# Opening three key tiles side by side, squares summed in trees, the last weight unit in column halves, two low parts earlier

### What is the reference?

```python
xn = rms_norm(h, attn_norm_w[l])
z  = xn @ w_in[l]                       # 1024 -> q | k | v | GLU value | GLU gate | memory q | gates
q = rms_norm(zq, q_norm_w); k = rms_norm(zk, k_norm_w)      # per head of 128
A = dilated_window_attention(q, k, v, bias, window, dilation)   # 3 groups of 4 heads
C = pointwise(silu(layer_norm(causal_depthwise_conv(val * sigmoid(gate)))))
M = memory_cross_attention(zx_q, mem, ...)
h = h + (g_A * P_A(A) + g_C * P_C(C) + g_M * P_M(M)) @ w_out[l]
hn = rms_norm(h, ffn_norm_w[l])
a, gt = split(causal_depthwise_conv(hn @ w_up[l], ffn_conv_w[l], ffn_conv_b[l]))
h = h + (silu(gt) * a) @ w_down[l]
```

### Which lines change?

- The first three token tiles are taken side by side. Their columns arrive as four pieces (`x_first`, 384 KB each: 256 features of all three tiles), each followed by its weight unit; the first unit comes in two halves, one of them over ScalarE's queue. The third tile uses PSUM bank 0, the fourth bank 1. High and low parts are made piece by piece and block by block.
- Warm-up products go from 24 to 15. The fourth x tile stands first in slot 1 of the ring, the fifth and sixth tile a slot sooner; key tiles are turned and copied in a changed order; rows are loaded in the order of the new ring.
- Two sums of eight blocks of squares (`own_sum`, `h_sum`) are made by three adds of halves, not by one reduction.
- The first step of V has the low parts of its units made among the maxima of the scores.
- ScalarE signals each block of `conv_up`, and VectorE begins after two of four.
- The last down-projection unit is done in two halves of 256 columns, each added and stored by itself; the residual of one half is added beforehand.

The diff, cut to its core:

```diff
@@ -262,7 +262,7 @@
             else:
-                xs.append(Unit("x", st.tile, 0 if st.it < 4 else st.it - 2, st.it, st.it))
+                xs.append(Unit("x", st.tile, 0 if st.it < 4 else 1 if st.it == 4 else 3 if st.it == 5 else st.it - 2, st.it, st.it))
                 rows.append(Unit("row", st.tile, st.it, st.it + 1, st.it))
...
@@ -271,8 +271,9 @@
             for u in units + splits + xs + rows}
-    for n, u in enumerate((xs[0], splits[0], xs[1])):
+    for n, u in enumerate((*xs[:3], splits[0])):
         rank[id(u)] = (0, 0, 0, n)
+    rank[id(xs[3])] = (1, 0, 0, 0)
     ring = sorted(units + splits + xs + rows, key=lambda u: rank[id(u)])
...
@@ -403,6 +407,8 @@
     PAIRS = [st for st in steps if "pair" in st.jobs]
+    FIRST = K_STEPS[:3]
+    X_FIFTH = X_TILE["x", K_STEPS[4].tile]
     for n, st in enumerate(PAIRS):
...
@@ -716,6 +725,19 @@
 
+        def load_first(sp):
+            for i, e in enumerate(FIRST[0].units):
+                sp.dma_start(first_x[:, i].rearrange("p t k c -> p (t k c)"), x_first[i]).then_inc(first_loaded[i], 16)
+                if i:
+                    load_entry(sp, e)
+                else:
+                    sp.dma_start(homes[e.home][:, 1], w_units[e.place][:, CW:2 * CW]).then_inc(w_loaded[e.home], 16)
+
+        def load_first_act(act):
+            e = FIRST[0].units[0]
+            act.dma_start(norm_w[:], norms).then_inc(norms_loaded, 16)
+            act.dma_start(homes[e.home][:, 0], w_units[e.place][:, 0:CW]).then_inc(first_weight_loaded, 16)
+
         def raw_of(e):
...
@@ -769,8 +791,58 @@
 
+        def start_tile_ready(eng, start, last, i, n):
+            if i < KT // UNIT_K - 1:
+                eng.wait_ge(start, 4 * i + (2 + n if n else 1))
+            else:
+                eng.wait_ge(last, n + 1)
+
+        def start_weight_ready(eng, start, last, i, kk):
+            if kk:
+                eng.wait_ge(last, i + 1)
+            else:
+                eng.wait_ge(start, 4 * i + (2 if i < KT // UNIT_K - 1 else 1))
+
+        def first_raw(i, n):
+            return first_x[:, i, n].rearrange("p k c -> p (k c)")
+
+        def first_part(st, part, i):
+            return tile_parts("x", st.tile)[part][:, i * UNIT_K:(i + 1) * UNIT_K].rearrange("p k c -> p (k c)")
+
+        def start_act(act):
+            last = KT // UNIT_K - 1
+            for i, e in enumerate(FIRST[0].units):
+                act.wait_ge(first_loaded[i], 16)
+                for n, st in enumerate(FIRST):
+                    nc.scalar.copy(first_part(st, 0, i), first_raw(i, n)).then_inc(start_hi if i < last else xt_hi, 1)
+                    if n != 1:
+                        kk = n // 2
+                        if i == 0 and kk == 0:
+                            act.wait_ge(first_weight_loaded, 16)
+                            act.wait_ge(norms_loaded, 16)
+                        else:
+                            wait_entry(act, e)
+                        c = N_ATT + i * UNIT_K + kk
+                        nc.scalar.activation(whi[:, e.m, kk], raw_of(e)[:, kk], ACT.Copy,
+                                             scale=norm_w[:, c:c + 1]).then_inc(w_hi if kk else start_hi, 1)
+
+        def start_dve(dve):
+            last = KT // UNIT_K - 1
+            for i, e in enumerate(FIRST[0].units):
+                for n, st in enumerate(FIRST):
+                    start_tile_ready(dve, start_hi, xt_hi, i, n)
+                    nc.vector.tensor_tensor(first_part(st, 1, i), first_raw(i, n), first_part(st, 0, i).bitcast(F32),
+                                            ALU.subtract).then_inc(start_lo if i < last else xt_lo, 1)
+                    if n != 1:
+                        kk = n // 2
+                        start_weight_ready(dve, start_hi, w_hi, i, kk)
+                        c = N_ATT + i * UNIT_K + kk
+                        nc.vector.scalar_tensor_tensor(wlo[:, e.m, kk], raw_of(e)[:, kk], norm_w[:, c:c + 1],
+                                                       whi[:, e.m, kk].bitcast(F32), ALU.mult, ALU.subtract
+                                                       ).then_inc(w_lo if kk else start_lo, 1)
+
         def low_on_pool(e):
-            return e.what == "x" and e.m > 2
+            return e.what == "x" and e.m > 4
 
...
@@ -785,6 +857,7 @@
         def pairs_pe(pe):
+            wait_banks(pe, 1)
             pe.wait_ge(ones_set, 1)
...
@@ -943,7 +1016,7 @@
         P_DVE_0, P_DVE_1, P_DVE_2, P_DVE_3 = 1, 5, 9, 12
-        WARM = 24
+        WARM = 15
         state = dict(tok=0, turn=0, eps=0)
...
@@ -951,42 +1024,29 @@
 
-        def first_low_pe(pe, st, i):
-            e, hi = st.units[i], tile_parts("x", st.tile)[0]
-            pe.wait_ge(w_lo, e.m + 1)
-            for kk in range(UNIT_K):
-                mm = nc.tensor.matmul(psum[:, st.bank, :], hi[:, i * UNIT_K + kk], wlo[:, e.m, kk], start=False,
-                                      stop=i == len(st.units) - 1 and kk == UNIT_K - 1, skip_group_check=True)
-            if i == len(st.units) - 1:
-                mm.then_inc(tok_done, 1)
-
-        def first_pe(pe, both):
-            for n, st in enumerate(both):
-                st.bank = 4 + n
-            for i, e in enumerate(both[0].units):
-                for st in both:
-                    hi, lo = tile_parts("x", st.tile)
-                    dst = psum[:, st.bank, :]
-                    x = X_TILE["x", st.tile].m
-                    pe.wait_ge(xt_hi, x + 1)
-                    pe.wait_ge(w_hi, e.m + 1)
-                    for kk in range(UNIT_K):
-                        nc.tensor.matmul(dst, hi[:, i * UNIT_K + kk], whi[:, e.m, kk], start=i == 0 and kk == 0, stop=False,
-                                         skip_group_check=True)
-                    pe.wait_ge(xt_lo, x + 1)
-                    for kk in range(UNIT_K):
-                        nc.tensor.matmul(dst, lo[:, i * UNIT_K + kk], whi[:, e.m, kk], start=False, stop=False, skip_group_check=True)
-                    if i == 0:
-                        first_low_pe(pe, st, i)
-                if i:
-                    for st in both:
-                        first_low_pe(pe, st, i)
-            for st in both:
+        def first_pe(pe):
+            for st, st.bank in zip(FIRST, (4, 5, 0)):
                 frees([st.bank], (k_scaled, st.i + 1))
+            for i, e in enumerate(FIRST[0].units):
+                for kk in range(UNIT_K):
+                    k = i * UNIT_K + kk
+                    start_weight_ready(pe, start_hi, w_hi, i, kk)
+                    for n, st in enumerate(FIRST):
+                        hi, lo = tile_parts("x", st.tile)
+                        start_tile_ready(pe, start_hi, xt_hi, i, n)
+                        nc.tensor.matmul(psum[:, st.bank, :], hi[:, k], whi[:, e.m, kk], start=k == 0, stop=False, skip_group_check=True)
+                        start_tile_ready(pe, start_lo, xt_lo, i, n)
+                        nc.tensor.matmul(psum[:, st.bank, :], lo[:, k], whi[:, e.m, kk], start=False, stop=False, skip_group_check=True)
+                    start_weight_ready(pe, start_lo, w_lo, i, kk)
+                    for st in FIRST:
+                        mm = nc.tensor.matmul(psum[:, st.bank, :], tile_parts("x", st.tile)[0][:, k], wlo[:, e.m, kk], start=False,
+                                              stop=k == KT - 1, skip_group_check=True)
+                        if k == KT - 1:
+                            mm.then_inc(tok_done, 1)
 
         def tokens_pe(pe, st):
-            if st.it == PAIR_IT + 2:
-                bank = 0
+            if st.it == FIRST[-1].it + 1:
+                bank = 1
             else:
...
@@ -1006,7 +1066,7 @@
                     pair_pe(pe, st)
-                if i == 1 and feature(st.it - 1, "q"):
+                if i == 2 and feature(st.it - 1, "q"):
                     q_pe_sums(pe, steps[st.it - 1])
...
@@ -1016,12 +1076,12 @@
                     if i == 0:
+                        lines_pe(pe)
+                    elif i == 3:
+                        lines_pe_turn(pe)
                         pairs_pe(pe)
-                        lines_pe(pe)
-                    elif i == 2:
-                        lines_pe_turn(pe)
                 for n, prev in enumerate(turned_in(st.it)):
-                    if i == (2 if st.it == PAIR_IT + 2 else 0 if st.it == PAIR_IT + 3 and n == 0 else 3):
+                    if i == (2 if st.it in (PAIR_IT + 3, PAIR_IT + 4) and n == 0 else 3):
                         k_pe_turn(pe, prev)
...
@@ -1052,7 +1112,11 @@
             dve.wait_ge(own_norm, OWN_SQUARED)
-            nc.vector.tensor_reduce(own_sum[:], own_sq[:].rearrange("p k r -> p r k"), AX.X, ALU.add).then_inc(own_norm, 1)
+            nc.vector.tensor_tensor(own_sq[:, 0:4], own_sq[:, 0:4], own_sq[:, 4:8], ALU.add).then_inc(own_norm, 1)
+            dve.wait_ge(own_norm, OWN_HALVED)
```

(124 more changed lines are left out.)

### Where does the old version spend its time?

How to read it: one execution, slowest core, us unless ns; L and a number is a source line. 1 busy time by engine, 2 the same in 40 slices (tenths; PEclk the granted TensorE clock), 3 DMA queues, 4 the chain that set the end, 5 groups by cost and what they waited for, 6 DMA issues and landing times.

```text
span 446.2 us, 7848 instructions; the slowest of 8 cores (443.5 to 446.2 us)
## 1 busy us (share of the span) xinstructions
PE 435.7 (98%) x3128; PEld 394.9 (88%) x3128; DVE 241.3 (54%) x510; ACT 191.7 (43%) x352; POOL 61.6 (14%) x92
## 2 busy tenths in 40 slices
PE   6999999999999999999999999999999999999996
PEld 6777867999869878999999989889999999999995
DVE  2635384425842899188991902163247755555444
ACT  4575782334423583487114111482025644343341
POOL 1076531622315300000000002000000000000000
PEclk9899999999999999999999999999999999999999
DMA  7999944519626499646799995969999999996001
GB/s 197 315 312 271 288 136 130 161 38 363 189 106 231 148 303 344 214 130 199 251 332 313 323 324 185 319 221 303 319 321 336 336 324 313 355 331 223 2 2 47
DMA packets 32769, 106.62 MB, mean 239 GB/s; under 512 B 5547, under 2 KB 6971, under 8 KB 32699
## 3 DMA queue, kind: packets, MB, share of 16 engines
q1 hardware_dynamic: 31580, 101.92, 70.3%
q10 hardware_dynamic: 1152, 4.19, 3.1%
HBM read 105.53 MB, written 0.55 MB: 238 GB/s over the span
## 4 chain that ended last, share of the span: by engine, by line
PE 69%; DVE 9%; issue 9%; DMA 5%; POOL 5%; ACT 2%; SPq 0%; POOLq 0%; ACTq 0%; DVEq 0%
PE psum L1176 39%; PE psum L894 6%; PE psum L896 5%; PE psum L895 5%; PE psum L1542 5%; DMA raw<-x_tiles 4%; PE psum L1583 3%; DVE wlo L747 2%; POOL k_rstd L1092 2%; DMA raw<-w_units 2%; POOL s_att L2095 1%; DVE neg_max L1346 1%; PE psum L820 1%; POOL k_ms L1088 1%; DVE q_rstd L1251 1%
## 5 line engine op out<-in xcount | busy, mean ns | idle before, releaser
L1176 PE MATMUL psum<-own,raw 128*128 128x130 f32 (+1 forms) x768 | 92.4, 279 | 0.0
L1176 PEld LDWEIGHTS psum<-own,raw 128*128 128x128 f32 x768 | 90.4, 191 | 0.6 <-issue 0.4
L1176 PEld LDWEIGHTS psum<-hn,raw 128*128 128x128 f32 x640 | 72.8, 191 | 1.3 <-issue 0.7
L1176 PE MATMUL psum<-hn,raw 128*128 128x130 f32 x640 | 73.0, 275 | 0.5 <-DVE hn L1828 0.5
L894 PE MATMUL psum<-wlo,x_hi 128*128 128x512 f32 x120 | 49.0, 408 | 0.9 <-DVE wlo L747 0.9
L896 PE MATMUL psum<-whi,x_lo 128*128 128x512 f32 x120 | 47.0, 391 | 0.0
L895 PE MATMUL psum<-whi,x_hi 128*128 128x512 f32 x120 | 46.9, 390 | 0.0
L1864 DVE SCALAR_TENSOR_TENSOR conv_up<-psum,vecs,conv_up 128x128 f32<-128x128 f32 x88 | 24.8, 345 | 36.9 <-ACT conv_up L1853 36.5
L747 DVE SCALAR_TENSOR_TENSOR wlo<-raw,norm_w,whi 128x512 fp32r<-128x512 f32 x48 | 33.4, 750 | 8.9 <-ACT whi L736 8.9
L736 ACT ACTIVATE whi<-raw,norm_w 128x512 fp32r<-128x512 f32 x48 | 31.2, 721 | 4.2 <-DMA raw<-w_units 3.9
L1622 DVE SCALAR_TENSOR_TENSOR conv_sum<-u,vecs,conv_sum 128x130 f32<-128x130 f32 x120 | 32.3, 347 | 0.0
(11 more groups left out here) (266 smaller groups left out, 668.0 us busy)
## 6 DMA issues: line engine op xcount, KB each, us to landing
raw<-w_units SPq DMA_DIRECT2D x166, 512.0 KB, 9.5
raw<-x_tiles SPq DMA_DIRECT2D x8, 512.0 KB, 15.1
raw<-x_rows SPq DMA_DIRECT2D x8, 512.0 KB, 15.7
x_class<-x_classes ACTq DMA_DIRECT2D x8, 512.0 KB, 13.0
s_att<-bias_lines SPq DMA_DIRECT2D x24, 64.0 KB
raw<-mem_rows SPq DMA_DIRECT2D x2, 512.0 KB, 7.6
raw<-mem_tiles SPq DMA_DIRECT2D x2, 512.0 KB, 4.0
own<-x_own SPq DMA_DIRECT2D x1, 640.0 KB, 17.0
```

The source lines that it names most:

```text
L1176: mm = nc.tensor.matmul(block(st.pair, f, 0, st.rows, st.rows), raw_of(e)[:, kk, f * P:(f + 1) * P], rhs[:, k, 0:st.rows], start=k == 0 an ...
```

### How fast was the old version?

| | before |
|---|---|
| time, median of 3 runs | 447.69 us (447.61 to 447.88) |
| the profiled execution's own time | 448.06 us |
| its span on the slowest core | 446.2 us (443.5 to 446.2 over the cores) |
| TensorE matmuls busy | 435.7 us, 98% |
| VectorE busy | 241.3 us, 54% |
| ScalarE busy | 191.7 us, 43% |
| GpSimd busy | 61.6 us, 14% |
| moved by DMA | 106.62 MB, 239 GB/s on average |

### What did the forecast say?

TensorE, busy 98% of the span, was taken as the bound. Gains of 1.8 us (opening), 1.1 us (middle) and 0.9 us (end) made 3.8 us, less 0.3 us for new waits: 447.7 - 3.5 = 444.2 us, range 442.6 to 446.2 us.

### What happened to the run time?

Change in run time: -1.5%.

The changed kernel takes 441.71 us (median of 4 runs, 441.06 to 443.16), the kernel before 447.78 us (447.61 to 449.32, 4 runs, the three of the table and a fourth). The ratio is 0.9847, with a 95% interval of 0.9826 to 0.9869: 1.5% faster, or 6.1 us.

The account below looks back on a forecast made before the run.

Parts of the forecast that it names:

- TensorE bounds the kernel throughout: Whole span: TensorE is busy 98% of it, so only idle or slow TensorE time can be won.
- The start: first real matmul from 10.32 to 8.1 us: Opening: 650 KB instead of 1,024 KB needed first saves 1.2 us, smaller high parts about 1 us more.
- The smaller high part: Opening, before the first real matmul: smaller high parts were to save about 1 us.
- the 256 KB left out of the first transfer: Opening: part of needing about 650 KB, not 1,024 KB, before the first matmul, 1.2 us less at 312 GB/s.
- The 72 matmuls need 16.5 us at full clock, and feeding by pieces costs 0.4 us: Opening, first three tiles: with the slow clock's 1.7 us, done at 26.7 us instead of about 28.5 us, gaining 1.8 us.
- the slow clock costs the same 1.7 us, as TensorE idles before it just as now: Opening: the loss to a slow TensorE clock was taken as unchanged by the edit, 1.7 us.
- the 11.0 us reckoned from the clock: Opening before the change: 48 matmuls took 12.7 us at granted clock 0.87, so 11.0 us at full clock.
- The middle: 1.1 us from the waits for V's low parts and pair_ss, less 0.3 us for new waits: Between the ends: waits of 0.9 and 0.5 us mostly go; three tiles asking for norms at once cost 0.3 us.
- The end: 0.3 us for g_lo, 0.35 us for the shorter add, 0.25 us for a shorter store: Last unit: g_lo wait goes, last add falls from 0.69 to some 0.35 us, last store halves; together 0.9 us.
- The strongest way to end slower (late rows and x tiles under saturated DMA engines): Opening: late rows and x tiles delay norms and PSUM banks; stalls of 5 us or so bring 449 us.

### Why was the prediction wrong?

What moved the time is a row of small waits between the opening and the end, and a start that came sooner: none of them is above 1.4 us in the median core, and together they are 5.5 us. The main cause of the measured outcome is that the parts behind the opening took about 3 us off TensorE's idle time: put back one by one they cost 0.89 us (own_sum by one reduction), 1.2 us (V's low parts behind the halo) and 0.74 us (the last unit whole), 2.8 us, and the kernel before with these parts alone was 3.7 us shorter in the median of its four cores at full clock, about 0.7 us of it a wait that lies ahead of their first instruction. The sooner start is 1.4 us, the later q sums 0.6 us, and about 0.7 us more lie between the first real matmul and the first query step, where a wait for GpSimd went that is told below. The forecast had about 1.7 us, net, for everything behind the opening, where these terms are 4.1 us.

- **TensorE bounds the kernel throughout, so only idle or slow TensorE time can be won.** Right. From the turning of the probabilities to the total of h_sum, where there was no idle time to take, 164.0 us stayed 164.0 us, though three adds took the place of a 2.06 us reduction on VectorE there.
- **The start: first real matmul from 10.32 to 8.1 us.** Right in size: median 8.34 us, 7.80 us on the core that had been read. The reason given was half wrong. The smaller high part counts (a whole unit took ScalarE two activations, 1.34 us, where now one of 0.72 us is enough), but the 256 KB left out of the first transfer counted nothing: with the unit whole on SyncE's queue the first matmul came at 7.55 us. And 10.32 us was one core's; the median core began at 9.74 us, so the usual gain was 1.4 us. On three of the eight cores (0, 2 and 6) the product had waited for nothing but the last of the 24 warm-up products; with 24 of them in the changed kernel it came 0.4 us later in the median, but the first query step at most 0.4 us later.
- **The 72 matmuls need 16.5 us at full clock, and feeding by pieces costs 0.4 us.** Right: 16.9 to 17.0 us on all seven cores at full clock (24.95 - 8.05 on core 0).
- **"the slow clock costs the same 1.7 us, as TensorE idles before it just as now".** This step failed. The fall is no constant of the kernel. Before, two of eight cores had it (3 and 7, clock 0.50 to 0.73 from 10 to 14 us), and six ran the opening at 1.0; after, it was core 2 alone in two of four executions, and no core in the other two. The executions took 443.16 and 442.31 us with it, and 441.10 and 441.06 us without. Its size was about right where it came: core 2 took 18.5 us for the 72 matmuls, the others 16.9 to 17.0 us. Before it was smaller than the forecast had worked out, as the six cores at full clock took 11.5 to 12.3 us for their first 48 matmuls and not the 11.0 us reckoned from the clock, against 12.6 and 12.7 us with the fall. Nor is it all of the miss, as the executions with a fall lie below 444.2 us too. The idle time ahead of the work bears on it and does not settle it. Core 2 idled 1.7 us and fell, core 1 idled 2.2 us in the same execution and did not:

```profile
8.32 0.50 PE L1037 MATMUL psum<-whi,x_hi 128*128 128x512 f32 x1 [2.23 <-ACT whi L826]
10.00:12.00 2.00, 2.00 (x10) 1.65 (x9) 1.11 (x3) 1.14 (x3) 0.00 (x0) 1.00 1.07 327
```

In the eight profiled executions of this case, of 64 cores, the nine whose clock fell had idled 1.56 to 2.84 us between the warm-up and the first real matmul; six others had idled 1.60 to 2.40 us and kept their clock, and so did all 49 that had idled for 1.55 us or less. The Trainium skill, "TensorE: Matmul & The Clock Gate", section "What's actually happening", says that the window by which the chip judges TensorE is free-running and does not reset when a kernel starts; that is in agreement with a fall that changes from core to core and run to run, and no run here shows the window itself.
- **The middle: 1.1 us from the waits for V's low parts and pair_ss, less 0.3 us for new waits.** This step failed most: 0.8 us were forecast, and 2.7 us are shown by putting parts back one by one. The mechanism was right and the size was not, as waits were left out that stood in the list read from core 3 of the kernel before:

```profile
PE psum L1116 <- DVE k_normed L1098: 1.1, 4, 0.6
PE psum L1236 <- ACT k_t L1139: 0.4, 1, 0.4
PE psum L1045 <- issue: 0.3, 1, 0.3
```

V's low parts gave 1.2 us, not 0.9 (put back alone, the stretch grew from 28.25 to 29.4 us). own_sum in three adds instead of one reduction of 2.5 us gave 0.89 us that the sum did not have at all: the 0.3 us at its total, booked as issue, and 0.6 us for k_normed behind it. Asking for the sums of q's squares one weight unit later gave 0.61 us; the wait for k_t that it took away is booked as 0.4 us. The wait for pair_ss, 0.5 us, was counted, but it stood on core 3 alone. The turning of the second key tile waited 0.1 to 0.8 us for k_normed before, another amount on each core, and on no core after. On core 5, with 0.79 us, GpSimd first made the low part of the fourth token tile (2.40 us, begun at 25.77 us when the tile had landed), and only then the norm of the second key tile. The change gives the low parts of the fourth and fifth tile to VectorE, and GpSimd goes from one norm to the next; that this move alone takes the wait away is argued from the rows, and was not tried by itself. No new wait of note came: 0.3 us had been set against it.
- **The end: 0.3 us for g_lo, 0.35 us for the shorter add, 0.25 us for a shorter store.** The sum of the first two was about right, 0.65 us forecast and 0.74 us measured by putting the end back, though the add of 256 columns takes 0.43 us and so is only 0.26 us shorter; what the rest is was not tried. The third failed: 2.50 us from the last add to the end before, 2.53 us after.
- **The strongest way to end slower (late rows and x tiles under saturated DMA engines).** Did not come. The DMA share was 0.90 to 1.01 on all eight cores, both from 6 to 10 us and from 10 to 27 us, and every undisturbed core worked through the opening without a wait for a tile or a row, but for 0.2 us at its second product.

In all, on the core that was read (core 3): 446.2 us before and 438.2 us after, 8.0 us, of which 2.5 us are the start, 2.7 us the stretch to the first query step (own_sum, pair_ss, a lost fall of the clock), 0.7 us the q sums, 1.2 us V, 0.7 us the end and 0.2 us the store. The metric won 6.1 us since another core is now the slowest. The forecast had read one core, and so took a fault of that core for a property of the kernel.

What stays open: it is not shown that the three tiles side by side, apart from the sooner start, bring anything in TensorE's time. With the old opening and the late parts, the three cores without the wait for GpSimd needed 71.7 to 71.8 us from the first matmul to the first query step, and the new opening needs 71.7 us. What the new opening does is take the spread away (71.67 to 71.94 us in seven cores, and 72.7 to 74.4 us before). The reordered turning and the new ring order were not put back by themselves.

### What carries over to other kernels?

Where TensorE is busy for 98% of the span, list every wait of TensorE's, those of 0.2 to 0.5 us and those booked as issue too, and price each against the change; here three that were passed over were worth 0.9, 0.6 and up to 0.8 us. A kernel on eight cores is to be read on several cores: what differs between them in one execution (the start, a fall of the clock) must be taken out of the sum and put into the range. A VectorE reduction on an engine that is busy for 54% of the span can still cost, when the work queued behind it feeds TensorE: 0.8 us less in one reduction was 0.9 us of the time, and the same edit to another, which TensorE did not wait for, was nothing.

### What was not expected of the hardware?

- The same kernel had its TensorE clock fall to about half for 4 us at the start on some cores and not on others, with 1.7 us of idle time ahead where it fell and 2.2 us where it did not; no core that had idled less than 1.5 us fell. A fall cost 1.6 us of TensorE's time (18.5 us for the 72 matmuls, not 16.9 us). The executions with one were 1.2 and 2.1 us longer; in the latter the same core had also begun 0.9 us later than the median.
- 24 warm-up products held the first real matmul back by 1.4 us on a core whose data were ready at 7.0 us, and the first query step came no more than 0.4 us later than with 15.
- A half unit of 256 KB on a second queue, issued at 1.16 us, landed 6.4 us later, no sooner than a whole unit of 512 KB in SyncE's order (both at about 7.6 us on core 5).
- The end behind the last add is 2.5 us in the median for a store of 256 KB and of 128 KB alike.
